# Projection stage of a hybrid decoder step: order of the first loads, the root per tile, and an earlier copy of u

### What does this kernel compute?

```
hn = rms_norm(x, norm_mix_w)                       # x: 512 prompt + 64 sample rows, 1024 wide, f32
q, k, v, f_logit, u = split(hn @ w_in)             # w_in: 1024 x 2056 (512, 512, 512, 8, 512)
q, k = rms_norm(q per head), rms_norm(k per head)  # 8 heads of 64
logf = log_sigmoid(f_logit + b_forget)
# then forgetting attention (prompt, and sample over a paged cache), an S5 state space on u,
# the output projection, and a mixture of 64 experts with 8 per token
```

### What was edited?

The first tile of x is requested ahead of the six small vectors, then four slices of w_in, the second tile, four slices, and the other tiles. The mean square, root and reciprocal are done per tile. A root of a constant at ScalarE's start sets the activation table. The squares' main output goes to a part of uT instead of a part of qkn. ScalarE does the roots of tiles 1 and 2 ahead of the first q, and those of tiles 3 and 4 at the end of its rounds for tiles 0 and 1. TensorE transposes the second tile between slices 5 and 6 of the first tile's products instead of ahead of them. ScalarE copies the first group of u ahead of the last transposed q and k and of the forget values' exponent and logarithm.

```diff
             def _(sp):
+                sp.dma_start(x_in[:, 0, :], a["x_prompt"][0, 0:P, :]).then_inc(x_loaded[0], 16)
                 for name, at, n in (("norm_mix_w", NORM_MIX, 8), ...
                     sp.dma_start(vec_rows[at:at + n, :], ...
-                for t in range(TT):
+                def x_rows(t):
                     src = ...
                     sp.dma_start(x_in[0:rows(t), t, :], src).then_inc(x_loaded[t], 16)
-                for k in range(KD):
+                def weights(k):
                     sp.dma_start(w_in[:, k, :], a["w_in"][0, k * P:(k + 1) * P, :]).then_inc(w_loaded[k], 16)
+                for k in range(KD // 2):
+                    weights(k)
+                x_rows(1)
+                for k in range(KD // 2, KD):
+                    weights(k)
+                for t in range(2, TT):
+                    x_rows(t)
...
-                for t in range(TT):
+                def root_of_x(t):
                     n = rows(t)
                     act.wait_ge(x_loaded[t], 16)
                     if t:
                         act.drain()
-                    act.activation(qkn[0:n, 0, :, :].rearrange("p a n -> p (a n)"), x_in[0:n, t, :], ACT.Square,
-                                   accum_out=stat[0:n, 0, t:t + 1]).then_inc(sumsq_done, 1)
-                act.wait_ge(ms_done, 1)
-                act.activation(stat[:, 2, 0:PT], stat[:, 1, 0:PT], ACT.Sqrt)
-                act.activation(stat[0:T_S, 2, PT:TT], stat[0:T_S, 1, PT:TT], ACT.Sqrt).then_inc(root_done, 1)
+                    act.activation(scratch[0:n, :], x_in[0:n, t, :], ACT.Square, accum_out=stat[0:n, 0, t:t + 1]).then_inc(sumsq_done, 1)
+                    act.wait_ge(ms_done, t + 1)
+                    act.activation(stat[0:n, 2, t:t + 1], stat[0:n, 1, t:t + 1], ACT.Sqrt).then_inc(root_done, 1)
+
+                act.activation(hstat[:, 1, 2, 0:1], m.ones[:, 0:1], ACT.Sqrt)
+                root_of_x(0)
                 act.wait_ge(col_tr, 1)
                 act.copy(m.columns[:, :], pv[:, 0:32]).then_inc(col_done, 1)
+                root_of_x(1)
+                root_of_x(2)
...
                     if t >= 1:
                         transposed(t - 1)
+                    if t + 3 < TT:
+                        root_of_x(t + 3)
+
+                def u_copies(c):
+                    chunks = m.uT[:, c, :].rearrange("p (s n) -> p n s", s=L)
+                    act.wait_ge(u_mm, 2 * c + 1)
+                    act.copy(chunks[:, 0:NC_P, :], ...).then_inc(u_done, 1)
+                    act.wait_ge(u_mm, 2 * c + 2)
+                    act.copy(chunks[:, NC_P:NCH, :], ...).then_inc(u_done, 1)
+
+                u_copies(0)
                 transposed(TT - 1)
...
-                for i in range(2 * KS):
...
+                for c in range(1, KS):
+                    u_copies(c)
...
-                dve.wait_ge(sumsq_done, TT)
-                dve.tensor_scalar(stat[:, 1, 0:PT], ...
-                dve.wait_ge(root_done, 1)
-                dve.reciprocal(stat[:, 0, 0:PT], stat[:, 2, 0:PT])
...
                 def normed(t):
                     n = rows(t)
+                    dve.wait_ge(sumsq_done, t + 1)
+                    dve.tensor_scalar(stat[0:n, 1, t:t + 1], stat[0:n, 0, t:t + 1], 1.0 / D, EPS, ALU.mult, ALU.add).then_inc(ms_done, 1)
+                    dve.wait_ge(root_done, t + 1)
+                    dve.reciprocal(stat[0:n, 0, t:t + 1], stat[0:n, 2, t:t + 1])
+                    dve.drain()
...
                 normed(0)
+                to_xT(0)
                 normed(1)
-                to_xT(0)
...
                 x_transposes(0)
-                x_transposes(1)
                 pe.wait_ge(col_done, 1)
...
                         for k in range(KD):
                             pe.wait_ge(w_loaded[k], 16)
+                            if k == KD - 2:
+                                x_transposes(1)
```

More of the change, by code:

```diff
@@ L168, in project @@
         spare = m.mixT[:, :, :].rearrange("p a n -> p (a n)")
+        scratch = m.uT[:, :, :].rearrange("p a n -> p (a n)")[:, 0:D]
         lf_page = spare[:, 0:2 * PAGE * NH].rearrange("p (t x) -> p t x", t=2)
@@ L263, in _ @@
                         transposed(t - 1)
+                    if t + 3 < TT:
[3 more added lines that the diff above has]
+                    act.wait_ge(u_mm, 2 * c + 1)
+                    act.copy(chunks[:, 0:NC_P, :], pu[:, 0, :].rearrange("p (n s) -> p n s", s=L)).then_inc(u_done, 1)
+                    act.wait_ge(u_mm, 2 * c + 2)
+                    act.copy(chunks[:, NC_P:NCH, :], pu[:, 1, 0:T_S].rearrange("p (n s) -> p n s", s=L)).then_inc(u_done, 1)
+                u_copies(0)
                 transposed(TT - 1)
@@ L326, in next_part @@
                     dve.tensor_copy(bias_part[:, i], suffix[:, :, :, :]).then_inc(suffix_done, 1)
-                dve.wait_ge(sumsq_done, TT)
-                dve.tensor_scalar(stat[:, 1, 0:PT], stat[:, 0, 0:PT], 1.0 / D, EPS, ALU.mult, ALU.add)
-                dve.tensor_scalar(stat[0:T_S, 1, PT:TT], stat[0:T_S, 0, PT:TT], 1.0 / D, EPS, ALU.mult, ALU.add).then_inc(ms_done, 1)
-                dve.wait_ge(root_done, 1)
-                dve.reciprocal(stat[:, 0, 0:PT], stat[:, 2, 0:PT])
-                dve.reciprocal(stat[0:T_S, 0, PT:TT], stat[0:T_S, 2, PT:TT])
-                dve.drain()
                 def normed(t):
                     n = rows(t)
+                    dve.wait_ge(sumsq_done, t + 1)
[3 more added lines that the diff above has]
+                    dve.drain()
                     if t >= 2:
```

### What does the profiler show before the change?

How to read it: one execution, slowest core, us unless ns; L and a number is a source line. 1 busy time by engine, 2 the same in 40 slices (tenths; PEclk the granted TensorE clock), 3 DMA queues, 4 the chain that set the end, 5 groups by cost and what they waited for, 6 DMA issues and landing times. The chain is left out here.

```text
span 1682.3 us, 30837 instructions
## 1 busy us (share of the span) xinstructions
PE 1471.1 (87%) x10126; PEld 779.2 (46%) x10127; DVE 657.2 (39%) x1867; ACT 388.0 (23%) x1014; POOL 218.7 (13%) x292
## 2 busy tenths in 40 slices
PE   3999879999999999749887787876999999999967
PEld 2444546666677776424553333332333334444422
DVE  1323046777666766242352212222233333333323
ACT  2101135444444444310000111111111111111100
POOL 1000110004073320000001101111111111111100
PEclk9999869999999999979898889898999999999979
DMA  7112289998988989370007699999999999566267
GB/s 290 35 30 44 49 230 312 323 303 293 310 282 269 306 300 330 99 249 25 32 1 300 243 405 393 392 408 405 375 396 404 403 402 401 190 226 227 106 274 247
DMA packets 159292, 433.54 MB, mean 258 GB/s; under 512 B 48177, under 2 KB 50258, under 8 KB 132434
## 3 DMA queue, kind: packets, MB, share of 16 engines
q1 hardware_dynamic: 134144, 390.50, 63.7%
q0 software_dynamic: 14688, 38.82, 6.1%
q10 hardware_dynamic: 10354, 2.87, 0.9%
HBM read 409.41 MB, written 37.39 MB: 266 GB/s over the span
## 5 line engine op out<-in xcount | busy, mean ns | idle before, releaser
L2335 PE MATMUL ps_gu<-w_gu,mixT 128*32 128x512 f32 (+2 forms) x1664 | 357.1, 621 | 51.6 <-SPq L2130 50.7
L2335 PEld LDWEIGHTS ps_gu<-w_gu,mixT 128*32 128x32 f32 (+2 forms) x1664 | 123.7, 138 | 280.1 <-issue 266.8
L2352 PE MATMUL ps_y<-w_dn,aT_e 128*32 128x512 f32 (+2 forms) x832 | 175.9, 598 | 4.6 <-DVE aT_e L2277 2.4
L1352 PE MATMUL ps_kT<-ident,k_ring 128*128 128x128 f32 x1024 | 144.7, 284 | 17.0 <-DVE kT_grp L1006 9.4
L1352 PEld LDWEIGHTS ps_kT<-ident,k_ring 128*128 128x128 f32 x1024 | 116.2, 146 | 76.5 <-issue 47.6
L2275 DVE TENSOR_TENSOR act_in<-sil,ps_gu 128x256 f32<-128x256 f32 x48 | 20.2, 422 | 276.2 <-ACT sil L2219 276.2
L2174 POOL DMA_INDIRECT kT<-h_dram,idx x50 | 50.7, 1015 | 449.2 <-DVE idx L2251 449.2
L2219 ACT ACTIVATE sil<-ps_gu 128x256 f32<-128x256 f32 x48 | 18.4, 384 | 374.2 <-PE ps_gu L2335 374.2
L1006 DVE COPY kT_grp<-ps_kT 128x512 f32<-128x512 f32 x128 | 87.8, 686 | 42.3 <-PE ps_kT L1352 41.5
L2352 PEld LDWEIGHTS ps_y<-w_dn,aT_e 128*32 128x32 f32 (+2 forms) x832 | 55.5, 132 | 92.4 <-issue 84.1
L847 ACT COPY kT_grp<-ps_kT 128x512 f32<-128x512 f32 x128 | 75.1, 587 | 95.1 <-PE ps_kT L1352 95.1
(11 more groups left out here) (504 smaller groups left out, 1905.9 us busy)
## 6 DMA issues: line engine op xcount, KB each, us to landing
k_ring<-in_cache_k SPq DMA_DIRECT2D x256, 256.0 KB, 3.8
v_ring<-in_cache_v SPq DMA_DIRECT2D x256, 256.0 KB, 4.6
w_gu<-in_w_gate_e SPq DMA_DIRECT2D x64, 1024.0 KB, 7.6
w_gu<-in_w_up_e SPq DMA_DIRECT2D x64, 1024.0 KB, 10.8
w_dn<-in_w_down_e SPq DMA_DIRECT2D x64, 1024.0 KB, 8.7
w_gu<-parts_dram SPq DMA_DIRECT2D x6, 2048.0 KB, 19.1
w_in<-in_w_in SPq DMA_DIRECT2D x8, 1028.0 KB, 21.8
w_gu<-in_w_out SPq DMA_DIRECT2D x1, 4096.0 KB, 18.7
```

The source lines that it names most:

```text
L1352: last = pe.transpose(ps_kT[:, j % 2, e * PAGE:(e + 1) * PAGE], k_places[n % RING][:, e * DA + j * P:e * DA + (j + 1) * P], m.ident[:, :])
L2335: last = pe.matmul(ps_gu[at, :].rearrange("p (g n) -> p g n", g=2), xgT[:, u, k, at], w_gu[:, place, :, k, :].rearrange("p s g n -> p (s g ...
L2352: last = pe.matmul(ps_y[at, n, :], aT[:, j, at], w_dn[:, place, j, n * 512:(n + 1) * 512].rearrange("p s n -> p (s n)"), start=(j == 0), s ...
```

### How long did it take before?

| | us |
|---|---|
| median of three runs | 1684.0 (1674.58 to 1685.24) |
| profiled execution, its own time | 1683.99 |
| its span in the profile | 1682.3 |
| mean granted TensorE clock | 0.937 of full speed |
| TensorE busy | 1471.1 (87%) |
| VectorE busy | 657.2 (39%) |
| ScalarE busy | 388.0 (23%) |
| second stage's first instructions | at 204.3 |

### What happened to the run time?

Faster: a run takes 1.3% less time than it did.

The kernel after takes 1657.16 us (median of four, 1651.08 to 1660.45), the kernel before 1683.28 (four runs, 1674.58 to 1685.24): 26.1 us less. The ratio of the comparison is 0.9872 with a 95% interval of 0.9835 to 0.991, which is 21.5 us less (15 to 28). It isn't the quotient of the two medians, 0.9845; the same holds for the ratios of the experiments. The profiled execution took 1656.76 us, with a span of 1655.0.

What follows compares the result with a forecast made beforehand. The prediction took the first stage, which a barrier ends, to pass its savings to everything behind, with weight loads pacing the new start. Terms: 11 + 5 = 16 us, 1684 to 1668; predicted 1667 us, range 1659 to 1677.

Steps and rivals of the forecast that it cites:

- The start: First stage: earlier tile request, preloaded table and one-tile chain bring the second tile's q product to near 45 us, 11 gained.
- The weights set the pace: First stage: first tile's q products wait on weight slices, the last landing near 37 us; products end near 39.6.
- ScalarE's square of the third tile: First stage: ScalarE must do the third tile's square and root before the first q square; 1 us lost.
- The roots per tile among the rounds: First stage, between start and end: each tile's root runs where ScalarE idles; 0 us.
- The wait for the first copy of u: End of first stage: TensorE waits 5.0 us for ScalarE's copy behind two table loads; copying first gains 5 us.
- The way to no gain: First tile's products: TensorE at half clock, 5.2 us a slice, ends no earlier; 1687 us; slower overall given 0.03.

### Why was the prediction right, and where its sizes were off?

The main cause of the measured gain is the first stage, which ends 19.7 us earlier (the second stage's first product starts at 184.59 instead of 204.33 us), and everything behind its barrier moves with it. TensorE's first transposes start at 11.89 instead of 27.04 us, since they need the first tile of x alone, and the weights are requested early enough to feed the products behind them: 11.2 us earlier at the second tile's q product. At the end of the stage TensorE no longer waits 5.0 us for ScalarE's first copy of u, and the products behind that wait no longer run at a lowered clock: 6.8 us. The other 1.7 us are luck of the profiled runs, as the sum below shows. With 19.7 us of extra products put into the changed kernel's first stage, it took 1680.5 us, as long as the kernel before with 1680.2 (ratio 1.0006, 0.9981 to 1.0031).

- *The start, forecast at 11 us: right.* The forecast had the transposes at 13 us, the first products at 16, the last q product of the first tile ending at 39.6 and the second tile's q product at 45. They came at 11.89, 15.34, 39.69 and 44.86, against 56.10 for the last before: 11.2 us. The transposes were 1.1 us ahead of the forecast, since the first square began 3.1 us earlier than before (9.00 instead of 12.05) and not 2. From profile to profile the same start moves by about a microsecond: 54.90 in a kernel whose start was the old one, 44.07 and 45.46 in two with the new one. So the 11.2 us stand for 9.4 to 12.0. The gain needs two parts at once. With the root per tile and the loads in their old order, TensorE idled 8.68 us for the first slice of the weights and the second tile's q product came at 54.01, only 2.1 us early, and the kernel took 1668.0 us against 1680.2 (with the gain at u in it). With the new order, the early copy of u and one root for all tiles it came at 75.44, and the kernel took 1690.8 us, 0.7% more than before. Only together do they put 9 us on top of the 2.
- *"The weights set the pace": only in part.* The forecast let the last slice of the weights land near 37 us and the q products end one slice, 2.6 us, behind it, at 39.6. That time was right, the reason only half, and that they agree within 0.1 us is partly luck. The last slice was there when TensorE came to it at 37.8. From the first product at 15.34 to the last slice's end at 40.38, 25.0 us passed, 4.5 more than eight slices at 2.57: a slow first slice took 4.7 us instead of 2.6, the second tile's transposes, which now stand among the products, 0.9 us, and slices that came late 1.5 us. A wait of 1.48 us for the first slice stood ahead of it all. With the old order of the loads the same reasoning failed visibly: products paced by landings would have put the second tile's q product at 49 to 50 us, and it came at 54.0, as TensorE's own pace from the first slice on gives it.
- *ScalarE's square of the third tile, forecast at 1 us lost:* it held the first q square back by 0.6 us (q ended at 39.69, the square of q began at 40.30).
- *The roots per tile among the rounds, forecast at 0:* held. From the second tile's v product (58.66 instead of 71.61) to u (144.83 instead of 157.77) the lead stays at 12.9 us.
- *The wait for the first copy of u, forecast at 5 us: mechanism right, size off.* The idle 5.0 us went, and 1.7 us more, a term that the forecast left out: behind that wait the products ran at half clock at first. In all seven profiles the same 96 MATMULs took 27.89 and 29.02 us in the two kernels with the wait (so it cost 1.7 and 2.9 us beyond itself), and 26.17 in the five without it. In those two the granted clock behind the wait was 0.64 over 4.8 us and 0.50 over 5.5 us, the lower of the two levels being 1.2 GHz, after 5.0 us of idle; with the early copy it was 1.00. The Trainium skill, "TensorE: Matmul & The Clock Gate", section "What's actually happening", says that "the default state is throttled, and activity releases the throttle"; the traces agree for this wait. A kernel with the early copy alone took 1674.0 us against 1680.2, ratio 0.9966 (0.9939 to 0.9993).
- *The way to no gain, TensorE fed slice by slice at half clock:* it seems to have happened, for the first slice and no more, and cost 2.1 us. Its MATMULs took up to 1.19 us, where 0.59 is the usual time; that this was the clock is inferred from the factor of two, as the profile's clock column shows 1.00 there. The next seven slices ran at 2.6 us each, and one of them came 0.9 us late.
- *The sum.* 16 us were forecast, to 1667 us with a range of 1659 to 1677. The medians differ by 26.1 us, and 1657.2 lies 2 us below that range; the ratio of the comparison gives 21.5 us (15 to 28), or 1661.7, which lies within it. In 31 other runs the kernel before had a median of 1680.2, 3 us below that of the four. The first stage gave 19.7: 11.2 at the start, 5.1 at the wait for u, 1.7 at the half-clock products behind it, and 1.7 at the second tile's q products. This last is luck of the profiled runs: those products took 15.67 us before and 13.97 after, but 13.97 with the old start and 16.85 with the new one in two other kernels. The profiles differ by 7.6 us more behind the barrier, in unchanged code, and nothing shows that this belongs to the change: seven profiled kernels with the same later stages spent between 1469.4 and 1483.6 us there.

Span less the start of the second stage, worked out from the profiles, in us:

| kernel | second stage starts | span | the rest |
|---|---|---|---|
| before | 204.33 | 1682.3 | 1478.0 |
| after | 184.59 | 1655.0 | 1470.4 |
| early copy of u alone | 194.94 | 1666.1 | 1471.2 |
| after, copies of u put back | 194.82 | 1664.2 | 1469.4 |
| after, loads in the old order | 194.24 | 1670.9 | 1476.7 |
| after, with 19.7 us of extra products | 205.65 | 1689.2 | 1483.6 |
| new load order, one root for all, early copy of u | 213.88 | 1683.7 | 1469.8 |

The rest does not go with the time at which the second stage starts. It goes in part with TensorE's own pace: windows over the rest, in the kernel before and then in the kernel after, hold 9593 MATMULs each, which took 1306.45 and 1302.19 us. Over the seven profiles that busy time lies between 1301.8 and 1309.2 us. Why it varies stays open.

```profile
204.33:1682.30 1477.97, 1306.45 (x9593) 695.48 (x9593) 608.64 (x1764) 357.37 (x959) 213.03 (x271) 0.93 0.77 281
```

```profile
184.59:1655.00 1470.41, 1302.19 (x9593) 693.63 (x9593) 607.21 (x1764) 357.45 (x959) 212.23 (x271) 0.94 0.78 283
```

So an estimate of the change's own effect is 18.0 us (11.2, 5.1 and 1.7) to 19.7, that is 1663.6 to 1665.3 us from the 1683.3 of the kernel before, and the measured median lies 6 to 8 us below that.

### What carries over to other kernels?

The order of the loads, and how much of them a step waits for, are one change: request first what the first product needs, and let no reduction wait for data that was moved back. A wait that ends in dense TensorE work costs more than its idle time where the clock has fallen meanwhile (6.7 and 7.9 us for a wait of 5.0 in two kernels here), so price both. When a measured gain is larger than the stage that changed can give, put the same delay back into that stage and see whether the old time returns, and compare the unchanged part over several profiles, before believing in a gain elsewhere.

### What was unexpected of the hardware?

The same products behind the same idle time can run at either clock. The second tile's 32 MATMULs of q took 15.67 us in the kernel before, 15.47 in the one with the new order of loads and one root for all tiles, and 13.97 us in two others (the early copy of u alone; the changed kernel with the old order of loads), all four after TensorE had idled 1.14 us. After 1.46 and 1.70 us of idle they took 13.97, after 2.14 us 16.85. Windows over them show a clock of 0.56 in the kernel before and 1.00 in the kernel with only the early copy of u:

```profile
56.10:60.00 3.90, 3.90 (x5) 1.62 (x6) 3.90 (x12) 0.00 (x0) 0.00 (x0) 0.56 0.38 139
```

```profile
54.90:59.00 4.10, 4.10 (x10) 1.95 (x11) 4.10 (x13) 0.00 (x0) 0.00 (x0) 1.00 0.36 132
```

Five MATMULs start in the first window, ten in the second. The fourth tile's 32 MATMULs of q show it too, in both kernels: 16.38 us before and 16.39 after, against 13.90 for the third tile's, with the clock at 0.50 in the kernel before. Neither the change nor an experiment aims at these. What decides between the two levels after so short an idle time stays open.

```profile
109.43:114.00 4.57, 4.57 (x7) 1.99 (x7) 3.85 (x13) 0.00 (x0) 0.00 (x0) 0.50 0.23 73
```

At the very first products the clock column is no guide: the kernel after shows 1.00 there with six started in 4.66 us, half the later pace.

```profile
15.34:20.00 4.66, 4.66 (x6) 2.01 (x7) 0.00 (x0) 0.00 (x0) 0.00 (x0) 1.00 1.03 421
20.00:25.00 5.00, 4.92 (x12) 2.01 (x11) 0.00 (x0) 0.00 (x0) 0.00 (x0) 1.00 1.01 422
```

ScalarE's table loads took 1.28 us each, and the next activation began at once: in the kernel before the root began at 25.60 us, behind a load from 24.31. The Trainium skill, "ScalarE: Activation LUTs", section "What ACT_TABLE_LOAD costs", states about 1283 ns for the load, which agrees, and about 1380 ns more for a drain, which does not show here; the measurement decides.
